# Relative-position bias rows: eight products over four shifts each, made and placed in the prologue, with their tables in the x block

**Trace summary.** The page is one execution under the profiler, slowest core; times in us unless marked ns, Lnnn a source line. Parts: engine busy times, 40 slices in busy tenths (PEclk is TensorE's granted clock), DMA queues, the critical chain, the costliest instruction groups (busy, mean ns, idle before and its releaser), DMA issues.

```text
span 688.6 us, 7287 instructions; the slowest of 8 cores (682.4 to 688.6 us)
## 1 busy us (share of the span) xinstructions
PE 613.6 (89%) x3138; PEld 244.2 (35%) x3138; DVE 117.4 (17%) x195; ACT 82.2 (12%) x153; POOL 147.2 (21%) x203
## 2 busy tenths in 40 slices
PE   2697999999999999999999999978777999976676
PEld 0234643333333344435433345513222223311133
DVE  4010023200031000013000000000883801030100
ACT  1020030000301340011000223201000001000000
POOL 5206000730111210060000011089782500000000
PEclk9997599999999999999999999999999999999999
DMA  9999789999999999999999999999999999999996
GB/s 275 339 345 343 243 292 314 345 349 345 342 320 345 345 344 346 328 338 344 347 342 329 333 347 345 344 330 336 345 344 343 331 336 339 347 344 337 339 336 238
DMA packets 31809, 228.54 MB, mean 332 GB/s; under 512 B 3584, under 2 KB 3856, under 8 KB 4384
## 3 DMA queue, kind: packets, MB, share of 16 engines
q1 hardware_dynamic: 31392, 226.83, 96.5%
q0 software_dynamic: 208, 1.08, 0.5%
q10 hardware_dynamic: 176, 0.16, 0.1%
HBM read 227.79 MB, written 0.26 MB: 331 GB/s over the span
## 4 chain that ended last, share of the span: by engine, by line
PE 62%; DMA 37%; SPq 0%; issue 0%; ACT 0%
DMA raw<-in_stream 33%; PE acc L596 29%; PE acc L638 18%; DMA raw<-in_w_out 4%; PE side L722 2%; PE acc L627 2%; PE side L667 2%; PE acc L600 2%; PE side L746 2%; PE side L761 1%; PE acc L843 1%; PE acc L607 0%; PE acc L622 0%; SPq L524 0%; PE side L807 0%
## 5 line engine op out<-in xcount | busy, mean ns | idle before, releaser
L596 PE MATMUL acc<-raw,xs_prm 128*64 128x512 f32 x1088 | 266.1, 614 | 37.2 <-DMA raw<-in_stream 30.2
L596 PEld LDWEIGHTS acc<-raw,xs_prm 128*64 128x64 f32 x1088 | 68.4, 138 | 188.3 <-issue 133.2
L638 PE MATMUL acc<-raw,m_cols 128*128 128x512 f32 x128 | 61.9, 628 | 0.7 <-DMA raw<-in_stream 0.7
L638 PE MATMUL acc<-raw,x_own 128*128 128x512 f32 x96 | 48.5, 601 | 0.0
L1443 POOL TENSOR_TENSOR tab<-decay,cosines 128x512 f32<-128x512 f32 x4 | 5.1, 1270 | 152.4 <-PE side L761 106.2
L638 PEld LDWEIGHTS acc<-raw,m_cols 128*128 128x128 f32 x128 | 24.0, 198 | 37.0 <-issue 36.1
L638 PE MATMUL acc<-raw,x_lo 128*128 128x512 f32 x64 | 34.2, 617 | 0.0
L1317 DVE TENSOR_TENSOR_SCAN own_w<-ssm_par,own_z 128x64 f32<-128x64 f32 x64 | 26.9, 495 | 0.2 <-POOL own_z L1525 0.2
L638 PEld LDWEIGHTS acc<-raw,x_own 128*128 128x128 f32 x96 | 17.6, 190 | 25.6 <-issue 25.6
L596 PE MATMUL acc<-raw,y_ssm 128*64 128x512 f32 x64 | 16.3, 630 | 9.4 <-DMA raw<-in_stream 9.4
L596 PE MATMUL acc<-raw,y_conv 128*64 128x512 f32 x64 | 15.5, 604 | 8.4 <-DMA raw<-in_stream 8.4
(11 more groups left out here) (294 smaller groups left out, 544.3 us busy)
## 6 DMA issues: line engine op xcount, KB each, us to landing
raw<-in_stream SPq DMA_DIRECT2D x204, 1024.0 KB, 17.8
raw<-in_w_out SPq DMA_DIRECT2D x7, 1024.0 KB, 12.9
mem_rows<-in_mem SPq DMA_DIRECT2D x1, 2048.0 KB, 18.0
x_rest<-in_x_rest_t SPq DMA_DIRECT2D x1, 1536.0 KB, 28.1
bc<-in_ssm_bc POOLq DMA_DIRECT2D x1, 1024.0 KB, 12.2
xs_prm<-in_x_own_t SPq DMA_DIRECT2D x1, 698.0 KB, 4.4
raw<-in_w_out SPq DMA_DIRECT2D x1, 512.0 KB, 8.9
raw<-in_w_out SPq DMA_DIRECT2D x2, 256.0 KB, 9.1
```

The costliest lines, as they stand in the source:

```text
L596: last = pe.matmul(acc[half[h], g.banks[0], :], y[:, i, :], w[h], start=first, stop=final and not g.gate)
L638: last = pe.matmul(acc[:, b, :], a, w[k], start=kt == 0, stop=kt == g.kts - 1)
```

**Starting point.**

| what | number |
|---|---|
| time, median of 3 runs | 690.37 us |
| time of the profiled execution | 690.4 us |
| its span, slowest core (core 3) | 688.6 us |
| spans of cores 0 to 7 | 684.9, 682.6, 682.4, 688.6, 686.2, 688.0, 684.0, 686.7 us |
| TensorE matmul busy | 613.6 us (89%) |
| DMA of the weight queue | 226.83 MB, 96.5% of 16 engines' span |
| GB/s in an undisturbed slice | 345 |

**Task.**

```python
xn = rmsnorm(x, norm_g); memn = rmsnorm(mem, mem_norm_g)
(s_u, s_z, c_h, c_b, c_c, c_z, a_q, a_k, a_v, a_z, m_q, m_z) = split(xn @ w_in)
...
# swa_branch: 64 queries of a chunk against 128 keys, 16 heads, 32 buckets
qi = np.arange(CHUNK)[:, None]
kj = np.arange(SPAN)[None, :]
buckets = _t5_buckets(kj - (WINDOW_CHUNKS - 1) * CHUNK - qi)
bias = rel_bias[buckets]                 # [64, 128, 16]
logits = einsum(q, k) * ATT_HD ** -0.5 + bias
...
for bi, yb in enumerate((y_ssm, y_conv, y_att, y_mem)):
    merged += sigmoid(xn @ w_merge[bi] + b_merge[bi]) * (yb @ w_branch[bi])
x = x + merged @ w_out
```

**Modification.** The one-hot table is laid out four times in the 128 partitions, each copy shifted by one more position, and the bias table is laid out block-diagonally for four shifts (128 x 64). One product then gives four shifts for all 16 heads, and 8 products (16 passes) take the place of 32. Both tables come in the x block (698.0 KB before, 256 columns of float32 wider after), and the two loads through GpSimd are gone. Rows and placing stand ahead of the first weight tile, around the product that sums x's squares; ScalarE copies the rows in VectorE's place, into the same tile.

```diff
+    buckets = t5_buckets(CHUNK - 1 - np.arange(LINE + ROWS_SHIFTS))
+    hot = np.concatenate([buckets[None, n:n + LINE] == np.arange(BUCKETS)[:, None] for n in range(ROWS_SHIFTS)])
+    return np.concatenate([np.eye(P), lag, state_parity, hot], 1).astype(np.float32)
...
+        hot = const[:, CC_HOT:CC_HOT + LINE]
+        rel = prm[:, PC_REL:PC_REL + ROWS_SHIFTS * HEADS]
...
-                if t == LINE_AT:
-                    pe.wait_ge(*mem_columns(4))
-                    pe.wait_ge(s_rb, 32)
-                    for g in range(2):
-                        for n in range(SHIFTS):
-                            at, c = BLOCK_2 * g + n, (SHIFTS * g + n) * HEADS
-                            last = pe.matmul(side[:, 0, c:c + HEADS], onehot[:, at:at + P], rb[:, :], start=True, stop=True)
-                    ln_pe.inc(last, "line")
-                if t == LINE_AT + 2:
-                    pe.wait_ge(*ln_dve.after("line"))
...
-                    for a in range(KEYS // SHIFTS):
...
-                    ln_pe.inc(last, "bias")
...
+            pe.wait_ge(s_own, 16)
+            for g in range(2):
+                for n in range(0, SHIFTS, ROWS_SHIFTS):
+                    at, c = BLOCK_2 * g + n, (SHIFTS * g + n) * HEADS
+                    last = pe.matmul(side[:, 1, c:c + ROWS_SHIFTS * HEADS], hot[:, at:at + P], rel, start=True, stop=True)
+            ln_pe.inc(last, "line")
             pe.wait_ge(*xo_dve.after("sum"))
             xo_pe.inc(pe.matmul(side[:, 0, 0:CHUNK], ones, part[:, 0:CHUNK], start=True, stop=True), "ss")
+            pe.wait_ge(*ln_act.after("line"))
+            for a in range(KEYS // SHIFTS):
+                g = int(SHIFTS * a + CHUNK > P)
+                c = SHIFTS * a - BLOCK_2 * g
+                for h in range(HALVES):
+                    last = pe.matmul(side[half[h], 2 + a // 4, a % 4 * P:(a % 4 + 1) * P],
+                                     ident[:, c:c + CHUNK], line[:, g, :, WT * h:WT * (h + 1)], start=True, stop=True)
+            ln_pe.inc(last, "bias")
             pe.wait_ge(*xo_dve.after("xs"))
...
             xo_act.inc(act.activation(sq_flat[:, 0:XS], xs_prm[:, 0:XS], ACT.Square), "sq")
+            act.wait_ge(*ln_pe.after("line"))
+            ln_act.inc(act.activation(line[:, :, :, :].rearrange("p g n h -> p (g n h)"), side[:, 1, :], ACT.Copy), "line")
+            act.wait_ge(*ln_pe.after("bias"))
+            ln_act.inc(act.activation(bias[:, :, :].rearrange("p k f -> p (k f)"), side_flat[:, 2 * GC:4 * GC], ACT.Copy), "bias")
...
-            pool.dma_start(rb[:, :], rel_bias).then_inc(s_rb, 16)
-            pool.dma_start(onehot[:, :], const_onehot).then_inc(s_rb, 16)
```

More of the change, by code:

```diff
@@ L45 @@
 SHIFTS = 16
+ROWS_SHIFTS = 4
 BLOCK_2 = 48
@@ L69 @@
 PC_HALF = PC_ONE + 1
-PRM = PC_HALF + HALVES
+PC_REL = PC_HALF + HALVES
+PRM = PC_REL + ROWS_SHIFTS * HEADS
 XS = KT * CHUNK
@@ L74 @@
 CC_MS = CC_LAG + CHUNK
-CONST = CC_MS + 2
+CC_HOT = CC_MS + 2
+CONST = CC_HOT + LINE
 SSM, CONV, ATT, MEM = range(4)
@@ L225, in hybrid_block @@
     b_merge = dram("in_b_merge", (KT, GC))
-    rel_bias = dram("in_rel_bias", (BUCKETS, HEADS))
-    const_onehot = dram("in_onehot", (BUCKETS, LINE))
     out = nc.dram_tensor("out_0", (P, GC), F32, kind="ExternalOutput").ap()
@@ L272, in hybrid_block @@
         v_t = ry("v_t", 14, [P, WT, CHUNK + 2])
-        rb = ry("rb", 14, [BUCKETS, HEADS])
-        onehot = ry("onehot", 15, [BUCKETS, LINE])
         line = ry("line", 16, [P, 2, SHIFTS, HEADS])
@@ L357, in hybrid_block @@
         s_own, s_rest, s_mem = sem("s_own"), sem("s_rest"), sem("s_mem")
-        s_rb, s_bm = sem("s_rb"), sem("s_bm")
+        s_bm = sem("s_bm")
         s_bc, s_out = sem("s_bc"), sem("s_out")
@@ L374, in hybrid_block @@
         ln_pe = Steps(sem("ln_pe"), [("line", 1), ("bias", 1)])
-        ln_act = Steps(sem("ln_act"), [("bias", 1)])
-        ln_dve = Steps(sem("ln_dve"), [("line", 1), ("gain", 3), ("neg", 1)])
+        ln_act = Steps(sem("ln_act"), [("line", 1), ("bias", 1)])
+        ln_dve = Steps(sem("ln_dve"), [("gain", 3), ("neg", 1)])
         z_act = Steps(sem("z_act"), [(n, 1) for n in ZS])
@@ L464, in hybrid_block @@
         MEM_TR = 2
-        LINE_AT = MEM_TR + WT + 2
-        MA_Q = LINE_AT + 4
+        GAIN_AT = MEM_TR + WT + 2
+        MA_Q = GAIN_AT + 4
         X_AFTER = 12
@@ L653, in steps @@
                         pe.wait_ge(*xo_dve.after("xs"))
+                    if b == 1:
+                        pe.wait_ge(*ln_act.after("line"))
+                    elif b == 2:
+                        pe.wait_ge(*ln_act.after("bias"))
                     if b >= 4:
@@ L660, in steps @@
                     mn_pe.inc(last, "tr")
-                if t == LINE_AT:
-                    pe.wait_ge(*mem_columns(4))
-                    pe.wait_ge(s_rb, 32)
-                    for g in range(2):
-                        for n in range(SHIFTS):
-                            at, c = BLOCK_2 * g + n, (SHIFTS * g + n) * HEADS
-                            last = pe.matmul(side[:, 0, c:c + HEADS], onehot[:, at:at + P], rb[:, :], start=True, stop=True)
-                    ln_pe.inc(last, "line")
-                if t == LINE_AT + 2:
-                    pe.wait_ge(*ln_dve.after("line"))
-                    pe.wait_ge(*mem_columns(6))
-                    pe.wait_ge(*mem_columns(7))
-                    for a in range(KEYS // SHIFTS):
[L674 to L678, removed]
-                    ln_pe.inc(last, "bias")
                 if t == MA_Q:
@@ L685, in steps @@
                     pe.wait_ge(*xr_dve.after("sum"))
-                    pe.wait_ge(*ln_act.after("bias"))
+                    pe.wait_ge(*mem_columns(6))
                     xr_pe.inc(pe.matmul(side[:, 2, 0:REST], ones, part[:, :], start=True, stop=True), "ss")
@@ L689, in steps @@
                     pe.wait_ge(*km_dve.after("scale"))
-                    pe.wait_ge(*ln_dve.after("line"))
+                    pe.wait_ge(*mem_columns(4))
                     pe.wait_ge(*ma_act.after("qt"))
@@ L926, in steps @@
                                                   scale=prm[:, PC_MG + kt:PC_MG + kt + 1]), "cols")
-                if t == LINE_AT:
+                if t == GAIN_AT:
                     act.wait_ge(*xo_dve.after("sum"))
@@ L932, in steps @@
                         act.wait_ge(*mn_act.after("ss", r))
[L933 to L936, removed]
                 if t == end("mq") + 2:
@@ L1170, in steps @@
                                                      prm[:, PC_MG + kt:PC_MG + kt + 1], None, ALU.mult), "cols")
[L1171 to L1174, removed]
+                if t == GAIN_AT + 2:
                     ln_dve.inc(dve.tensor_tensor(stat[:, 24:25], prm[:, PC_QG:PC_QG + 1], prm[:, PC_KG:PC_KG + 1],
@@ L1179, in steps @@
                     ln_dve.inc(dve.tensor_scalar(stat[:, 27:28], prm[:, PC_NEG:PC_NEG + 1], 1.0, None, ALU.mult), "gain")
-                if t == LINE_AT + 3:
+                if t == GAIN_AT + 3:
                     dve.wait_ge(*sp_pool.after("den"))
@@ L1597 @@
                              c_by_state(a["c_re"]), c_by_state(a["c_im"])], 1)
-    block, onehot = constants()
+    block = constants()
+    rel_bias = pairs(a["rel_bias"].T).T
+    rel = np.zeros((ROWS_SHIFTS, BUCKETS, ROWS_SHIFTS, HEADS), np.float32)
+    for n in range(ROWS_SHIFTS):
+        rel[n, :, n] = rel_bias
+    rel = rel.reshape(P, ROWS_SHIFTS * HEADS)
     rows = lambda v: np.ascontiguousarray(v.reshape(2, P, D).transpose(1, 0, 2))
@@ L1603 @@
     common = {"in_mem": rows(a["mem"][0]), "in_stream": stream, "in_ssm_bc": np.ascontiguousarray(ssm_bc),
-              "in_b_merge": np.ascontiguousarray(a["b_merge"][0].reshape(KT, GC)),
-              "in_rel_bias": np.ascontiguousarray(pairs(a["rel_bias"].T).T), "in_onehot": onehot}
+              "in_b_merge": np.ascontiguousarray(a["b_merge"][0].reshape(KT, GC))}
     in_maps = []
@@ L1612 @@
         mine = np.broadcast_to(np.float32(np.arange(HALVES) == h), (P, HALVES))
-        own_t = np.concatenate([by_feature(own).reshape(P, XS), *prm, no_keys, np.ones((P, 1), np.float32), mine, block], 1)
+        own_t = np.concatenate([by_feature(own).reshape(P, XS), *prm, no_keys, np.ones((P, 1), np.float32), mine, rel, block], 1)
         in_maps.append({**common, "in_x_own_t": np.ascontiguousarray(own_t), "in_x_rest_t": by_feature(window[:REST]),
```

**Outcome.** Change in run time: +0.96%.

The changed kernel took 696.61 us (median of 6 executions, 695.81 to 697.76); the ratio to the kernel before is 1.0096, interval 1.007 to 1.0121, so it is slower by 1%. In each of these six executions at least one pair of cores had a mean granted clock of about 0.95 or less. The kernel before has six executions on record with it: 688.9, 690.4, 694.2, 709.3, 729.9 and 754.8 us. The ratio leaves out executions that are long beside the others of their kernel, and so sets falls of the changed kernel against undisturbed executions of the kernel before. The means of all six are 696.7 us for the changed kernel and 711.2 us for the kernel before.

The account below looks back on a forecast made before the run. The end was taken as set by the DMA total plus stretches when the weight queue had no buffer to fill. From 690.4 us, 4.0 gained less 0.4 for the x block gave 686.8; further savings around 100 us, 686.4, range 683.5 to 690.0.

Parts of the forecast that it names:

- The queue that ran dry: Behind the old rows, weight tiles pile up and the DMA share falls; lost transfer 7.4 us on core 3, 5.1 on core 7.
- the sum: Core end times less lost transfer: 681.2 us for core 3, 681.6 for core 7, 684.6 for core 5.
- The prologue: Before the weight products, 16 passes of rows and 32 of placing fit TensorE's idle time; a 2 or 3 us delay is absorbed.
- the strongest way to a slower kernel: Rows delay x by over 5 us, half clock after the 56 to 60 us wait stays, queue still runs dry: 693 us.

**Why the prediction was wrong.**

I forecast 686.4 us, a gain of 0.6%; measured were 696.61 us, 1% slower, outside the range of 683.5 to 690.0.

**The main cause.** TensorE's clock fell on a pair of cores to 0.81, in each of the six timed executions. In the profiled one cores 0 and 1 went from 1.00 to 0.81 at about 68 us and stayed there some 160 us. TensorE, far more than the weights, then bounds them: from 60 to 600 us it waited 0.2 us for weights on core 0, where core 2 at full clock waited 31.3 us. They ended at 695.3 us, the other six at 680.6 to 683.1 us, and the slowest core is the metric. The 0.2 us covers a second fall of these cores, from 414 us on; four cores of a later execution with the early fall alone waited 18 to 22 us and ended just as late, at 695.5 to 696.8 us. The change opens this because the old rows, 13.8 us of small products during which TensorE went down to half clock, lay over the very moment, 67 to 69 us, in which the clock falls when weight products run instead: all 24 cores of three profiled executions with such a stretch stood at 0.50 to 0.55 then. With 64 such passes of no use put back into the changed kernel, 8 of 10 executions were free of the fall and the median was 690.4 us, against 698.0 us beside it for the changed kernel, of which 5 of 9 fell. These counts alone are small; what carries the argument is that none of 63 executions of kernels with such a stretch in the stream (the kernel before and the changed one with those passes) took from 695 to 705 us, and 18 of 36 of the changed kernel and its variants without it did.

The kernel before has a rarer and longer fall in place of this one: 13 of those 63 took 708 us or more, and none of the 36. So "slower by 1%" holds beside the executions of the kernel before without a fall. In the mean of all executions the two took the same in one set, 693.8 us changed and 693.6 us before, and the changed kernel took less in the first, 696.7 against 711.2 us.

**The queue that ran dry: right.** The step was that the old rows let the weight buffers fill up and cost the slowest core 7.4 us of transfer, and others 3 to 5 us. After the change the DMA share in the stretches of 4 us from 80 to 96 us is 0.96 to 1.03 on all eight cores, and the six cores without the early fall ended at 680.6 to 683.1 us, where the sum had 681 to 685 us. In a later set the four executions of the changed kernel in which no clock fell took 686.7 to 688.0 us, ratio 0.9954 (0.9931 to 0.9977). The forecast of 686.4 us is near these, 0.3 us under the fastest, and near no others.

**The prologue: right.** Its products, 7.4 us in all, found room while TensorE waited for the norm of x. The first weight product came 0.86 us later than before, at 14.78 us, and the wait for the third tile shrank from 3.26 to 2.95 us. With rows and placing moved back into the stream at their new, short size, 5 of 6 executions fell all the same and the sixth took 687.0 us, so the prologue isn't what made the kernel slower.

**The step that failed** was the clock. I took the granted clock of the trace of before, 1.00 or, after a pause, 0.50, as all that could happen, and named as the strongest way to a slower kernel that half clock would stay on through weight products, with 693 us. The half clock did not stay: on seven of the eight cores of one profiled execution it had not come or was over by 65 us, on the last by 67 us. What came was a third level, which that trace doesn't show at all, and which cost more than the gain. The Trainium skill has it in "TensorE: Matmul & The Clock Gate", section "Seeing it yourself": a peak-current limiter that takes a whole die to 13/16 of 2.4 GHz once a third core of that die starts dense matmuls, and holds it while the load lasts. The level agrees with the measured 0.81. The extent doesn't: here a pair of cores fell while the other pair of its die stayed at 1.00, and the fallen pair was back at 1.00 after some 160 us with TensorE as busy as before. The measurement decides.

**What stays open.** Why a given pair falls and its neighbour doesn't is not known; core 4 of a profiled execution had the same work within a microsecond of core 0 and kept its clock. With GpSimd's two large multiplications moved some 15 us later, or 4 us earlier, only 1 of 7 and 1 of 8 executions fell, but one of these fell at 68 us with GpSimd idle. These two ran on another chip, without the changed kernel beside them, so a part of GpSimd is not shown. The rate of falls also differs from one set to the next: 6 of 6 and 5 of 9 for the same changed kernel. The kernel before has falls of its own (3 of 33 executions, 5 of 14 on the other chip, 3 of 6 beside the first set), of 709 to 756 us; where in the stream they lie wasn't seen, as no such execution was profiled, nor why none of that length came in the 36 executions without the old rows' long stretch. With the short rows and the placing back in the stream the executions with a fall took 3 to 4 us more than the changed kernel's, which is open too.

**What to carry to other kernels.**

When weights and TensorE are nearly in balance, a stretch of poor TensorE work can be what holds its clock up later: before removing one, ask what dense work will stand in its place. After such a change look at the clock of every core in several executions before crediting or blaming the change, and sort them by it, for both kernels; the changed kernel was 0.5% faster or 1% and more slower than the undisturbed kernel before by whether a pair of cores had fallen. Then look at the mean beside the median: a frequent small fall and a rare large one can cost the same.

**What the runs showed of the hardware.**

- The granted clock has a level of 0.81 that comes on two neighbouring cores together, within about 1 us of each other, lasts some 160 us, and ends under full load.
- The early one came at 67 to 69 us on all eight cores recorded with it, with TensorE busy with weight products after a pause and at 1.00 since 64 us or earlier. Three of the eight had not left 1.00 in that pause. No core that stood at 0.50 then fell.
- In one profiled execution two pairs fell between 406 and 415 us, one of them for the second time. That late fall alone costs nothing here: cores 4 and 5, at 0.951 and 0.954, ended at 681.3 and 681.5 us, since they have waits for weights to give there.
- Small products of 32x128 by 32x16, back to back, keep TensorE busy all the time and yet let its clock go down to 0.50 in the midst of them (4.00 us busy of 4, clock 0.85 from 64 to 68 us and 0.50 from 68 to 72).
- The prologue runs at half clock although the profile shows 1.00 there. A pass of the new rows takes 421 ns in the prologue; with the rows back in the stream it took 421 ns on core 0, at a granted clock of 0.50, and 275 ns on core 1, at 1.00. Likewise a pass of placing took 273 ns at 86 us before the change and 421 ns in the prologue. The records of the clock seem to begin only behind it.
